# One decoder layer on eight cores: both gates ahead of the second keys, and the cache pages gathered early

## Chip, cores and metric

The program runs on one Trainium2 chip, on 8 cores at once, with the same program and other data on each core. The metric is device time in microseconds of the slowest core. Engines are TensorE (PE), VectorE (DVE), ScalarE (ACT), GpSimd (POOL) and SyncE (SP), which only issues DMAs here. Each engine takes its instructions in the order in which they are written.

## What is computed

One layer of a decoder serves a prompt of 512 tokens and 8 samples of 4 tokens with the same weights. A core owns 64 prompt tokens and one sample, and computes the keys and values of all prompt tokens itself.

```python
h  = rmsnorm(x);  z = h @ w_in     # [q_fox|k_fox|v_fox|f_fox|q_dsw|k_dsw|v_dsw|g_fox|g_dsw]
A  = fox attention:  logit = q.k/8 + sum of log sigmoid(f) between key and query, causal
     (samples: over 8 gathered cache pages of 128 keys, then 4 new keys)
B  = dilated window attention, qk-norm and rotary (samples: over 640 rows of a window buffer)
m  = sigmoid(g_fox) * (A @ w_o_fox) + sigmoid(g_dsw) * (B @ w_o_dsw)
x  = x + m @ w_out
x  = x + (silu(u @ w_gate) * (u @ w_up)) @ w_down,   u = rmsnorm(x)   # hidden 2816
```

## The kernel before, in words

The weights come in *units* of 128 x 2048 floats (1 MB), loaded by SyncE in one fixed order into 8 *ring places*, later also into 8 further places where finished data lay. `place_of(n)` gives the place of unit n. SyncE waits until the last product that uses a place's former unit is done (`wait_unit_used`), then issues the load. A wait holds up all loads behind it.

TensorE works through the list `JOBS`: per branch (0 forgetting, 1 dilated) four key tiles `("k", i)`, the samples' value product `("vg", br)`, the own queries `("q", br)`, four value tiles `("v", br, t)`, and between the branches gate A `("g", 0)` and the sums over log gates `("ft",)`, `("c",)`. Jobs alternate between two pairs of PSUM banks; a job waits until the job two before it has been copied (`main_used`).

Key and value products have three passes: ScalarE rounds a weight unit (`round_w`, to `w_rounded`), VectorE subtracts to get the rest (`rest_w`, over the raw unit), and the products are rounded x rounded, rest x rounded, rounded x rest of x. `round_w(q)` and `rest_w(q)` exist for q = 0 to 7, two halves for each of first keys, first values, second keys, second values. Queries, gates and all later products take the weights as they are. `mean(r)` and `rstd(r)` give the inverse norm of each key and query tile.

After the jobs comes attention of the own prompt tokens, 8 head pairs in a software pipeline over TensorE, VectorE and ScalarE. Gate B's product is spread over this pipeline and what follows as a filler. Then come the samples' scores for both branches, their softmax, the transposed probabilities, the sample outputs, the output products (`wo` units 20 to 23), the merge, `w_out` (`wx`, 24 to 27), and the feed forward part: 24 gate and up units (`ff`) and 11 down units (`dn`).

The 8 cache pages of the samples (0.53 MB each) are gathered by GpSimd with indirect DMAs into the space of x, after the last value tile. From their log gates GpSimd forms prefix sums, which TensorE needs at lines 1074 to 1077. `win_k` and `win_v` are copies of the window buffers from DRAM to DRAM (2 MB each) on SyncE's queue.

Of the kernel before, what the change touches and what calls it, by code (L numbers as in the profile page):

```python
# [19 lines left out]
D, TP, DB, DS = 1024, 512, 8, 4  # L20
HD, H = 64, 8
# [18 lines left out]
KF, QF, VF, GA, KDW, QDW, VDW, GB = range(8)  # L40
# [20 lines left out]
EXTRA = 8  # L61

# [15 lines left out]
def program(nc, x, late, win, wo, wx, ff, dn, par, cst1, cst2, csel, cpage, pages, table, dk, dv, sk, sv,  # L78
# [4 lines left out]
    with ctx:  # L83
# [63 lines left out]
        cache = at_("fox_pages", XA, [NPG, 2 * W + H])  # L147
# [21 lines left out]
        dvr = [at_(f"dsw_sample_values{c}", WA + NP * ND + c * W, [W]) for c in range(3)] + [put(f"dsw_sample_values{c}", [W]) for c in (3, 4)]  # L169

        RA = room(RING * UNIT)
        places = [RA + UNIT * s for s in range(RING)] + [KA + UNIT * s for s in range(4)] + [WA, WA + UNIT] + \
# [3 lines left out]
        def place_of(n):  # L176

            if n < U_FF:
                return n % RING
            e = (n - U_FF) % (RING + EXTRA)  # L180
            return RING + e if e < EXTRA else (U_WO + e - EXTRA) % RING
# [33 lines left out]
        negs = at_("minus_cumsum_sample", QA, [NPG, PAGE], part=NPG * H)  # L215
        negn = put("minus_cumsum_new", [DS], part=H)
        SF, SD = at_("fox_sample_probs", SA, [PAST + DS]), at_("dsw_sample_probs", SA + 1032, [ND + DS])
        PS = [at_("fox_sample_probs_T", SA + 2560, [NPG + 1, 32]), at_("dsw_sample_probs_T", SA + 2848, [NDW + 1, 32])]
        OS = at_("sample_out_rows", SA + 1704, [2, 128])
# [10 lines left out]
        def pair(b):  # L230
# [27 lines left out]
        gbs_ps, gb_ps, gbs_ok = sem("gate_b_smp_in_psum"), sem("gate_b_steps_done"), sem("gate_b_smp_copied")  # L258
        gs_ok, mo_ps, m_ok, mt_ps, mt_ok, h_ps, h_ok, ht_ps, un_ok, hsq_ok, hms_ps, hln_ok, hrs_ok = [sem("merge_" + s) for s in (
            "gates_sigmoid", "parts_in_psum", "ready", "T_in_psum", "T_copied", "out_in_psum", "residual_ready", "residual_T_in_psum", "normed", "squared",  # L260
# [6 lines left out]
        class Steps:  # L267
# [8 lines left out]
            def wait(self):  # L276
# [4 lines left out]
        JOBS = ([("k", i) for i in range(4)] + [("vg", 0), ("q", 0), ("r",), ("f",), ("vt", 0)] + V_TILES[0] + [("ft",), ("g", 0), ("c",)] +  # L281
                [("k", i) for i in range(4, 8)] + [("vg", 1), ("q", 1), ("vt", 1)] + V_TILES[1])
# [66 lines left out]
        def _(sp):  # L349
            def unit(n):  # L350
# [5 lines left out]
                elif n >= U_FF:  # L356
                    sp.wait_ge(o_ps, 2 * NP)
                    sp.wait_ge(kN_ok, 1)
                    sp.wait_ge(kv_stored, 16 * 2)
# [996 lines left out]
```

## Time and profile before

| | |
|---|---|
| median of 3 runs | 343.02 us (341.83 to 375.91) |
| profiled execution | 340.78 us |
| its span, slowest core (3) | 338.9 us |
| spans of all cores | 335.3 to 338.9 us |
| TensorE busy | 301.7 us (89%) |
| DMA | 80.81 MB, mean 238 GB/s |

The profiled execution's own time is 1.9 us above the span of its slowest core, and 2.2 us below the median. Times in the rows count from the start of the span. In a row of a timeline, the brackets at the end give how long the engine stood idle before it and who released it; "issue" means that no cause is recorded.

### The profile page before, as it was taken

Reading aid. Unit: us, or ns where it says so; the run is one execution under the profiler, and the core shown is the slowest. Engines: PE = TensorE matmul, PEld = TensorE weight load, DVE = VectorE, ACT = ScalarE, POOL = GpSimd, SP = SyncE. Lnnn points to the kernel's source line nnn. Section 1 sums busy time; section 2 is a strip of 40 time slices with the busy share of each in tenths; the row PEclk is TensorE's granted clock in tenths of the full one; section 3 lists DMA queues with packets and bytes.
Section 4 is the critical chain, followed back from the end, with each engine's and each line's share of the span. In section 5 each row is a group of like instructions: output and inputs, shape, how many; then the busy total and the mean of one; then the engine's idle time right before and its main releaser. Section 6 shows DMA issues by size and latency. Waiting matters only on the chain.

```text
span 338.9 us, 6749 instructions; the slowest of 8 cores (335.3 to 338.9 us)
## 1 busy us (share of the span) xinstructions
PE 301.7 (89%) x3033; PEld 195.8 (58%) x3033; DVE 99.1 (29%) x171; ACT 114.0 (34%) x178; POOL 24.8 (7%) x47
## 2 busy tenths in 40 slices
PE   0498997499999999599969999999999999999686
PEld 0298977278649996378623653533433343447686
DVE  0796116510041487850110632112300200202000
ACT  2756778431412377842102641330220200101000
POOL 3134100010000000001271000000000000000000
PEclk9999999989999999899987999999999999999999
DMA  6999947930057706790299999999999999999911
GB/s 146 318 334 328 324 139 231 268 123 2 19 228 229 271 0 223 183 332 8 27 173 294 320 339 345 335 341 336 329 345 317 314 319 288 318 348 314 343 47 37
DMA packets 14240, 80.81 MB, mean 238 GB/s; under 512 B 2774, under 2 KB 3222, under 8 KB 6978
## 3 DMA queue, kind: packets, MB, share of 16 engines
q1 hardware_dynamic: 11314, 75.19, 68.8%
q0 software_dynamic: 1184, 4.23, 4.6%
q10 hardware_dynamic: 1712, 0.94, 1.8%
q8 instruction: 24, 0.39, 0.5%
q14 instruction: 6, 0.05, 0.1%
HBM read 79.52 MB, written 5.02 MB: 249 GB/s over the span
## 4 chain that ended last, share of the span: by engine, by line
PE 81%; DVE 7%; ACT 4%; issue 4%; DMA 4%; SPq 0%; ACTq 0%; DVEq 0%
PE psum L913 20%; PE psum L992 14%; PE psum L919 12%; PE psum L936 12%; PE psum L861 9%; DMA unit_place<-win 4%; PE psum L880 2%; DVE w_rest L657 2%; PE psum L906 2%; ACT w_rounded L476 2%; PE psum L1088 1%; PE psum L1069 1%; PE psum L1153 1%; PE psum L1004 1%; PE psum L1131 1%
## 5 line engine op out<-in xcount | busy, mean ns | idle before, releaser
L913 PE MATMUL psum<-unit_place,normed 128*64 128x512 f32 (+1 forms) x192 | 40.4, 563 | 0.0
L657 DVE TENSOR_TENSOR w_rest<-unit_place,w_rounded 128x2048 fp32r<-128x2048 f32 x8 | 18.3, 2290 | 28.0 <-ACT w_rounded L476 28.0
L861 PE MATMUL psum<-hidden,unit_place 128*64 128x68 f32 x704 | 21.8, 223 | 4.2 <-issue 4.2
L913 PEld LDWEIGHTS psum<-unit_place,normed 128*64 128x64 f32 x192 | 12.9, 136 | 21.7 <-issue 21.7
L992 PE MATMUL psum<-w_rounded,x_rounded 128*128 128x512 f32 x64 | 18.6, 438 | 6.5 <-ACT logf_abs L528 3.6
L861 PEld LDWEIGHTS psum<-hidden,unit_place 128*64 128x64 f32 x704 | 21.2, 137 | 4.9 <-issue 4.9
L919 PE MATMUL psum<-unit_place,normed 128*32 128x256 f32 x352 | 23.2, 382 | 0.0
L936 PE MATMUL psum<-x_rounded,w_rounded 128*128 128x258 f32 x128 | 19.3, 307 | 1.9 <-ACT w_rounded L476 1.9
L919 PEld LDWEIGHTS psum<-unit_place,normed 128*32 128x32 f32 x352 | 11.1, 109 | 15.2 <-issue 8.9
L936 PEld LDWEIGHTS psum<-x_rounded,w_rounded 128*128 128x128 f32 x128 | 17.7, 206 | 3.6 <-ACT w_rounded L476 3.1
L992 PEld LDWEIGHTS psum<-w_rounded,x_rounded 128*128 128x128 f32 x64 | 13.0, 206 | 11.4 <-ACT logf_abs L528 4.5
L848 DVE SCALAR_TENSOR_TENSOR ffn_rows<-psum,rstd,ffn_rows 128x512 f32<-128x512 f32 (+1 forms) x3 | 2.1, 706 | 58.9 <-ACT ffn_rows L632 58.9
L936 PE MATMUL psum<-x_rounded,w_rest 128*128 128x258 f32 x128 | 17.1, 284 | 0.9 <-DVE w_rest L657 0.9
L992 PE MATMUL psum<-w_rest,x_rounded 128*128 128x512 f32 x64 | 17.3, 415 | 0.0
L520 ACT ACTIVATE values<-psum,x_rstd_by_token 128x512 f32<-128x512 f32 x8 | 5.5, 688 | 34.7 <-PE psum L992 34.7
L936 PE MATMUL psum<-x_rest,w_rounded 128*128 128x258 f32 x128 | 17.1, 283 | 0.0
L936 PEld LDWEIGHTS psum<-x_rounded,w_rest 128*128 128x128 f32 x128 | 16.1, 189 | 1.1 <-DVE w_rest L657 1.1
L913 PE MATMUL psum<-unit_place,x_own_normed 128*64 128x512 f32 x64 | 16.2, 635 | 0.4 <-ACT values L520 0.4
L992 PE MATMUL psum<-w_rounded,x_rest 128*128 128x512 f32 x64 | 16.2, 395 | 0.0
L936 PEld LDWEIGHTS psum<-x_rest,w_rounded 128*128 128x128 f32 x128 | 16.1, 189 | 0.0
L476 ACT CAST w_rounded<-unit_place 128x2048 fp32r<-128x2048 f32 x8 | 15.1, 1898 | 2.7 <-DMA unit_place<-win 2.7
L992 PEld LDWEIGHTS psum<-w_rest,x_rounded 128*128 128x128 f32 x64 | 13.2, 206 | 3.3
(257 smaller groups left out, 401.7 us busy)
## 6 DMA issues: line engine op xcount, KB each, us to landing
unit_place<-win SPq DMA_DIRECT2D x20, 1024.0 KB, 12.2
unit_place<-ff SPq DMA_DIRECT2D x16, 1024.0 KB, 21.2
unit_place<-dn SPq DMA_DIRECT2D x11, 1024.0 KB, 26.4
unit_place<-ff SPq DMA_DIRECT2D x8, 768.0 KB, 23.6
unit_place<-wo SPq DMA_DIRECT2D x4, 1024.0 KB, 12.8
unit_place<-wx SPq DMA_DIRECT2D x4, 1024.0 KB, 16.7
x_whole<-x SPq DMA_DIRECT2D x4, 516.0 KB, 11.4
win_k<-sk SPq DMA_DIRECT2D x1, 2040.0 KB, 18.8
```

Source lines behind the costliest of these rows:

```text
L476: nc.scalar.copy(wh[:, q % 2], ring_raw[place_of(n)]).then_inc(wh_ok, 1)
L520: nc.scalar.activation(vr[:, br, t], bank[b], ACT.Copy, scale=rxT[:, t:t + 1]).then_inc(main_used, 1)
L657: V.tensor_tensor(ring_rest[s], ring_raw[s], wh[:, q % 2].bitcast(f32), ALU.subtract).then_inc(wl_ok, 1)
L861: i = mm(out[g:g + 64], w_[:, g:g + 64], x_, start=start, stop=stop, **kw)
L880: i = mm(score_bank(n), QB[:, n], kT[:, n, 0:TP], start=True, stop=(n >= NP))
L906: i = mm(bank[4 + hf][:, 0:n], headw, sq[r % 2][:, hf * HN:hf * HN + n], start=True, stop=True)
L913: i = mm(out[64 * h:64 * h + 64, 0:n], x_[:, 0:OWN], w_[:, n * h:n * h + n], start=first, stop=last)
L919: i = mm(out[32 * j:32 * j + 32, 0:256], x_[:, S0:OW], w_[:, 256 * j:256 * j + 256], start=first, stop=last, skip_group_check=True)
L936: i = mm(bank[bank_of(j) + hf][:, 0:HN], w_part((KF, KDW)[br], k)[a][:, m * 128:m * 128 + 128], xpart[e][:, k, hf * HN:hf * HN + HN], star ...
L992: i = mm(bank[b], xpart[e][:, k, t * 128:t * 128 + 128], w_part(blk[br], k)[a], start=(n == 0 and k == 0), stop=(n == 2 and k == KT - 1))
L1004: i = mm(bank[b][g:g + 32], xo[:, k, S0:OW], w_whole(n0 + k // 4, k % 4), start=(k < 4), stop=(k >= 4), skip_group_check=True)
L1069: i = nc.tensor.transpose(bank[3 + m % 2][:, c * 128:c * 128 + 128], P[m % 3][:, c * 128:c * 128 + 128], ident)
```

## The change

1. Gate B becomes a job `("g", 1)` right behind the sums over log gates, and the dilated queries `("q", 1)` follow it; both now stand ahead of the second keys. The filler matmuls in the prompt attention are gone. ScalarE applies the sigmoid at the copy.
2. The units are renumbered (gate B 10 to 13, dilated queries 14 and 15, second keys 16 and 17, second values 18 and 19), and their places come from a table. Units 12 and 13 replace the first values' units, 14 to 17 those of gate A, 18 and 19 those of the dilated queries. `win_v` moves ahead of unit 14.
3. GpSimd gathers the pages when gate B is done, into ring places 2 to 5 (seven pages) and over `dsw_sample_values` 3 and 4 (the last). Those two rows of values are loaded after the samples' forgetting output.
4. The first two value tiles are one piece, `value_pair`, which takes the first weight half of both tiles before the second half, and waits for each half by itself.
5. The page sums follow the second `value_pair`; the samples' forgetting scores stand between value tiles 2 and 3, the transposed probabilities behind tile 3, the output behind the first three prompt scores. The dilated sample part stays behind the prompt attention, now mixed with the output products.

```diff
-BLOCK_COL = [W, 0, 2 * W, G0, KVF + W, KVF, KVF + 2 * W, G0 + D]
-U_OF = [0, 2, 4, 6, 10, 12, 14, 16]
+BLOCK_COL = [W, 0, 2 * W, G0, G0 + D, KVF, KVF + W, KVF + 2 * W]
+U_OF = [0, 2, 4, 6, 10, 14, 16, 18]
...
-        JOBS = ([("k", i) for i in range(4)] + [("vg", 0), ("q", 0), ("r",), ("f",), ("vt", 0)] + V_TILES[0] + [("ft",), ("g", 0), ("c",)] +
-                [("k", i) for i in range(4, 8)] + [("vg", 1), ("q", 1), ("vt", 1)] + V_TILES[1])
+        JOBS = ([("k", i) for i in range(4)] + [("vg", 0), ("q", 0), ("r",), ("f",), ("vt", 0)] + V_TILES[0] + [("ft",), ("g", 0), ("c",), ("g", 1), ("q", 1)] +
+                [("k", i) for i in range(4, 8)] + [("vg", 1)] + V_TILES[1][0:2] + [("vt", 1)] + V_TILES[1][2:])
...
-            for n in range(RING + 4, U_WO + 2):
+            unit(12)
+            unit(13)
+            sp.dma_start(win_v, sv[DS:PAST]).then_inc(win_stored, 16)
+            for n in range(14, U_WO + 2):
                 unit(n)
-            sp.dma_start(win_v, sv[DS:PAST]).then_inc(win_stored, 16)
             wait_block_used(sp, VDW)
-            sp.wait_ge(cache_in[NPG // 2 - 1], 16)
             sp.dma_start(dkT, dk).then_inc(dsw_in, 16)
-            for c in range(NDW):
+            for c in range(3):
+                sp.dma_start(dvr[c], dv[c]).then_inc(dsw_in, 16)
+            sp.wait_ge(so_ps, 1)
+            for c in range(3, NDW):
                 sp.dma_start(dvr[c], dv[c]).then_inc(dsw_in, 16)
...
-            wait_block_used(pool, VDW)
+            wait_block_used(pool, GB)
             for n in range(NPG):
-                pool.indirect_dma_start(out=cache[:, n, :], out_offset=None, in_=table,
+                pool.indirect_dma_start(out=page[n], out_offset=None, in_=table,
...
+            def value_pair(br, h):
+
+                j = job_no[("v", br, 0)]
+                for a in range(2):
+                    pe.wait_ge((wh_ok, wl_ok)[a], 4 * br + 3 + h)
+                    for t in range(2):
+                        if h + a == 0:
+                            pe.wait_ge(main_used, j - 1 + t)
+                        for e in range(2 - a):
+                            for k in range(4 * h, 4 * h + 4):
+                                i = mm(bank[bank_of(j + t)], xpart[e][:, k, t * 128:t * 128 + 128], w_part((VF, VDW)[br], k)[a],
+                                       start=(h + a + e == 0 and k == 0), stop=(h + a == 2 and k == KT - 1))
+                        if h + a == 2:
+                            i.then_inc(main_ps, 1)
```

SyncE's queue from the first window copy on, before. The units named `win` here are, in order, those with numbers 12 to 19; `main_product` is the count of finished jobs:

```order
L390 DMA win_k<-sk 32x16320
L374 DMA unit_place_106<-win 128x2048 [waits main_product]
L374 DMA unit_place_107<-win 128x2048 [waits main_product]
L374 DMA unit_place_108<-win 128x2048 [waits main_product]
...
L374 DMA unit_place_107<-wo 128x2048 [waits main_product]
L393 DMA win_v<-sv 32x16320
L396 DMA dsw_sample_keys<-dk 128x2560 [waits page_in3,main_product]
```

The same place now; the two loads into places 103 and 104 ahead of 109 and 110 are the second keys:

```order
L396 DMA win_k<-sk 32x16320
L380 DMA unit_place_107<-win 128x2048 [waits main_product]
L380 DMA unit_place_108<-win 128x2048 [waits main_product]
L399 DMA win_v<-sv 32x16320
L380 DMA unit_place_109<-win 128x2048 [waits main_product]
L380 DMA unit_place_110<-win 128x2048 [waits main_product]
L380 DMA unit_place_103<-win 128x2048 [waits main_product]
L380 DMA unit_place_104<-win 128x2048 [waits main_product]
```

`win_v` has moved ahead of the queries' and the second keys' units.

TensorE behind the sums over log gates, before; the sums are the `logf_tile_sums` rows, and `x_rounded` with `w_rounded` is the first pass of the second keys:

```order
L1037 MATMUL psum<-consts_masks,logf_tile_sums 8x128
L936 MATMUL psum<-x_rounded,w_rounded 128x258 [waits w_rest_ready,main_copied]
L936 MATMUL psum<-x_rounded,w_rounded 128x258 x15
L936 MATMUL psum<-x_rounded,w_rest_96 128x258 x8
L936 MATMUL psum<-x_rounded,w_rest_97 128x258 x8
```

Now (the rows between, left out, are the rest of gate B and of the queries):

```order
L1143 MATMUL psum<-consts_masks,logf_tile_sums 8x128
L938 MATMUL psum<-unit_place_105,x_own_normed 64x512 [waits w_in2,main_copied]
...
L886 MATMUL psum<-x_own_normed,unit_place_109 64x68 [waits w_in7,w_in6,main_copied]
...
L961 MATMUL psum<-x_rounded,w_rounded 128x258 [waits w_rest_ready,main_copied]
L961 MATMUL psum<-x_rounded,w_rounded 128x258 x15
```

Gate B and the dilated queries have come between the sums and the second keys.

TensorE at the end of the value tiles, now: the samples' forgetting scores (lines 1004 to 1014) stand between two value tiles (line 1098):

```order
L1098 MATMUL psum<-w_rounded,x_rest 128x512 x8
L1004 MATMUL psum<-minus_cumsum_sample,consts_page_rows 128x512 [waits new_keys_copied,sample_cumsum_copied,query_blocks_ready]
L1008 MATMUL psum<-fox_pages,sample_query_blocks 32x512 x4
...
L1014 MATMUL psum<-sample_new_keys,sample_query_blocks 32x4 x4
L1098 MATMUL psum<-w_rounded,x_rounded 128x512 [waits main_copied]
```

They stood behind the whole prompt attention before.

## Rows read from the trace of the kernel before

**Rows 1.** The page, core 3: span, busy times, DMA rate in 40 slices, chain.

```profile
span 338.9 us, 6749 instructions; the slowest of 8 cores (335.3 to 338.9 us)
PE 301.7 (89%) x3033; PEld 195.8 (58%) x3033; DVE 99.1 (29%) x171; ACT 114.0 (34%) x178; POOL 24.8 (7%) x47
...
GB/s 146 318 334 328 324 139 231 268 123 2 19 228 229 271 0 223 183 332 8 27 173 294 320 339 345 335 341 336 329 345 317 314 319 288 318 348 314 343 47 37
...
PE 81%; DVE 7%; ACT 4%; issue 4%; DMA 4%; SPq 0%; ACTq 0%; DVEq 0%
```

**Rows 2.** The chain in order of time, core 3: start, us, what.

```profile
54.83 1.79 ACT w_rounded L476
...
65.94 24.14 PE psum L992 x96
...
90.84 7.09 PE psum L913 x32
97.93 3.59 PE psum L919 x64
...
103.04 11.76 PE psum L936 x96
...
128.99 1.85 PE psum L1004 x16
...
149.29 16.71 PE psum L992 x72
...
231.41 0.43 DVE merge_parts_smp L811
```

**Rows 3.** Timeline of TensorE, core 3: start, us, instruction, idle before.

```profile
136.21 0.28 PE L861 MATMUL psum<-x_own_normed,unit_place 128*64 128x68 f32 x2 [1.43 <-issue]
...
141.47 3.29 PE L992 MATMUL psum<-w_rounded,x_rounded 128*128 128x512 f32 x8 [2.96 <-DVE w_rest L657]
...
170.19 3.43 PE L919 MATMUL psum<-unit_place,x_own_normed 128*32 128x256 f32 x46
...
184.58 0.66 PE L1069 MATMUL psum<-consts_first,probs 128*128 128x128 f32 x4
...
202.89 1.12 PE L1099 MATMUL psum<-minus_cumsum_sample,consts_page_rows 64*128 64x512 f32 x2
```

**Rows 4.** Core 5: its last gather and the page sums, by the timelines.

```profile
176.00 1.05 POOL L453 DMA_INDIRECT fox_pages<-table,page_rows  x1 [0.27 <-issue]
...
195.49 0.69 PE L1074 MATMUL psum<-consts_masks,logf_pages 128*64 128x128 f32 x2 [5.71 <-POOL logf_pages L462]
```

**Rows 5.** Busy time of the engines in stretches, granted clock, DMA share, GB/s.

```profile
103.50:117.80 14.30, 14.30 (x118) 14.18 (x118) 4.21 (x7) 3.53 (x6) 0.00 (x0) 1.00 0.86 294
187.40:194.20 6.80, 6.80 (x79) 4.44 (x76) 4.53 (x18) 4.44 (x13) 0.20 (x1) 1.00 1.00 320
...
326.00:336.00 10.00, 10.00 (x342) 9.96 (x338) 0.00 (x0) 0.39 (x1) 0.00 (x0) 1.00 0.02 5
...
66.90:70.30 3.40, 3.40 (x10) 2.65 (x9) 0.93 (x2) 3.36 (x6) 0.00 (x0) 0.50 0.92 288
```

**Rows 6.** Timeline of SyncE's issues, core 3.

```profile
90.10 0.81 SPq L374 DMA_DIRECT2D unit_place<-win  x2
...
101.58 3.50 SPq L374 DMA_DIRECT2D unit_place<-win  x4
...
183.32 0.34 SPq L396 DMA_DIRECT2D dsw_sample_keys<-dk  x1
```

**Rows 7.** The page, DMA issues: KB, us from issue to landing.

```profile
win_k<-sk SPq DMA_DIRECT2D x1, 2040.0 KB, 18.8
```

**Rows 8.** Timeline of GpSimd, core 3: the first gather.

```profile
166.88 1.06 POOL L453 DMA_INDIRECT fox_pages<-table,page_rows  x1 [11.83 <-PE psum L992]
```

**Rows 9.** Timelines of ScalarE and VectorE: rounding and rest of the second keys.

```profile
90.69 3.69 ACT L476 CAST w_rounded<-unit_place 128x2048 fp32r<-128x2048 f32 x2
...
95.10 2.28 DVE L657 TENSOR_TENSOR w_rest<-unit_place,w_rounded 128x2048 fp32r<-128x2048 f32 x1
```

More of the change, by code:

```diff
@@ L798, in _ @@
             V.tensor_scalar(snm[:, 1:2], smd[:, 2:3], -1.0, None, ALU.mult).then_inc(sm_ok, 1)
-            dve.wait_ge(se_ok, 2)
-            step.done(V.tensor_tensor(ssm[:, 3:4], ssm[:, 0:1], ssm[:, 1:2], ALU.add))
-            step.wait()
-            for br in range(2):
-                if br:
-                    dve.wait_ge(se_ok, 3)
-                V.reciprocal(sri[:, br:br + 1], ssm[:, 3 - br:4 - br]).then_inc(sr_ok, 1)
-            def merge(br, dst, src, gate, parts):
-                dve.wait_ge(mo_ps, parts)
-                step.done(V.tensor_tensor(dst, src, gate, ALU.mult))
-            dve.wait_ge(gs_ok, 1)
-            merge(0, m_p[:, 0], bank[0], zp[:, 0], 1)
-            merge(0, m_s[:, 0], bank[2][:, 0:256], zs[:, 0], 2)
+            merge(0, m_p[:, 0], bank[7], zp[:, 0], 1)
+            dve.wait_ge(se_ok, 3)
+            V.reciprocal(sri[:, 1:2], ssm[:, 2:3]).then_inc(sr_ok, 1)
+            merge(0, m_s[:, 0], bank[4][:, 0:256], zs[:, 0], 2)
             for i in range(2):
@@ new lines, in sample_turned @@
+            def sample_turned(br):
+                n, S = (NPG, NDW)[br], (SF, SD)[br]
+                at, new = ((2048, bank[3][0:DS, 128:256]), (0, bank[1][0:DS, 128:256]))[br]
+                pe.wait_ge(se_ok, br + 2)
+                if br == 0:
+                    pe.wait_ge(rs_ok, NNORM)
+                for ch in range(n):
+                    nc.tensor.transpose(psum[:, at + 128 * ch:at + 128 * ch + 128], S[:, 128 * ch:128 * ch + 128], ident)
+                nc.tensor.transpose(new, S[:, 128 * n:128 * n + DS], ident).then_inc(spT_ps, 1)
@@ new lines, in sample_out @@
+            def sample_out(br):
+                n = (NPG, NDW)[br]
+                pe.wait_ge(spT_ok, 2 * br + 2)
+                out = bank[(7, 2)[br]]
+                for ch in range(n):
+                    for c in range(NP):
+                        v = page[ch][:, W + 128 * c:W + 128 * c + 128] if br == 0 else dvr[ch][:, 128 * c:128 * c + 128]
+                        mm(out[32 * c:32 * c + 2 * DS, 0:128], PS[br][:, ch, 8 * c:8 * c + 8], v, start=(ch == 0), stop=False)
+                for c in range(NP):
+                    i = mm(out[32 * c:32 * c + 2 * DS, 0:128], PS[br][0:DS, n, 8 * c:8 * c + 8], vs[:, br, 128 * c:128 * c + 128], start=False, stop=True)
+                i.then_inc(so_ps, 1)
@@ new lines, in sample_out_turned, with branch_product @@
+            def sample_out_turned(br):
+                pe.wait_ge(os_ok, br + 1)
+                nc.tensor.transpose(bank[(7, 5)[br]][:, 128 - 128 * br:256 - 128 * br], OS[br], ident).then_inc(sot_ps, 1)
+            def branch_product(br, rows, out):
+                for k in range(NP):
+                    n = U_WO + 2 * br + k // 2
+                    wait_unit(pe, n)
+                    i = rows(out, A[:, NP * br + k], wide(n, k % 2), k == 0, k == NP - 1)
+                i.then_inc(mo_ps, 1)
```

326 lines of the change are left out of this document (172 added, 154 removed).

## Prediction

> **What bounds the kernel now.** First the page of the profile: TensorE is busy for 301.7 of 338.9 us, and the chain that ended last is TensorE for 81% [rows 1]. So time is won only where TensorE stands still. The profiled execution took 340.78 us, 1.9 us more than its span; the median of the runs shown is 343.02, 2.2 us above it. I work on the span and add at the end.
>
> Then the chain in order of time and TensorE's timeline, for the standstills. They are these. The chain runs through the second rounding of the value weights at 54.83 us and the tail of the gate logits to the first value matmul at 65.94 [rows 2]. On the dilated branch: 1.43 us without a recorded cause in the query product, and 2.96 us until the rest of the second value weights is there, at 141.47 [rows 3]. From 170.19 the 64 sample gate matmuls and the next 12 run until 184.58, where the same 64 had taken 3.59 us in the first gate [rows 2, 3]; 12 of the wide ones are 12/32 of 7.09 = 2.7 us. So 14.4 us passed for 6.3 us of work: 8.1 lost. Core 5 does not lose them there. It stands still for 5.71 us before the page sums, because the last of the eight page gathers, issued at 176.00, lands 18.87 us later [rows 4]. Both kinds of core end within 1 us of each other, so either way about 8 us are lost in this stage.
>
> Last the DMA queue, since the weights of the last stages stream at full rate from 183 us on: the final ten microseconds carry nothing (5 GB/s) [rows 5], so the stream ends near 326 us. The last of the eleven down units is needed some 2 us before TensorE's end at 336, at about 334. The stream has about 8 us to spare.
>
> **The change, part by part.** I follow core 3, with starts in its time.
>
> *Up to the second gate.* ScalarE rounds both halves of the first value weights straight after the fourth key, no longer between the query product and the third inverse norm. The chain had 1.79 us of that rounding [rows 2]; the copy of the sample values now stands behind both, so about half comes back. I take 1.0 us: the block of sums over log gates ends at 102.0 instead of 103.0. Gate sigmoids replace gate copies. The table load stands ahead of the wait and is hidden, and the sigmoid is done before the sums are; nothing.
>
> *Gate and queries moved ahead.* Gate B costs what gate A did, 7.09 + 3.59 = 10.7 us [rows 2]: 102.0 to 112.7. The dilated query product costs 5.7 us (128.99 + 1.85 to its last piece, which ends at 136.5 [rows 2, 3]). Both leave their old places, so moved work costs nothing by itself. What counts is whether their weights, and above all those of the second keys, are there.
>
> *The weights of the second keys.* Before, they were asked for during the first queries and were long there at 103.04. Now units 16 and 17 go into the two places of gate A's second half, and may only be asked for when gate A is done, at about 100.6 (before: the four units at 101.58 [rows 6]). Ahead of them on the same queue stand units 12 and 13, the window copy `win_v`, which the change moves forward to here, and 14 and 15. The copy with two units ahead of it is known from `win_k`: two units issued just ahead of it, and it landed 18.8 us after its own issue [rows 7]. Units 12 and 13 are issued at 89.2 (90.10 less 0.9 [rows 6]), so the three are through at about 108.8. Four units at 294 GB/s [rows 5] are 3.6 us each. Unit 15 lands at 115.5 (a little faster than 3.6, as nothing competes). The query product waits 2.8 us for it and ends at 121.2.
>
> Then the gather starts. GpSimd waits for gate B (112.7), and its first issue came 0.9 us after its condition, with packets some 3 us later [rows 8]: about 116.8. From there two queues share the engines. The nearest row is the stretch in which the last pages and the 1.31 MB of dilated keys ran together: 320 GB/s in all [rows 5], and the keys took that whole 6.8 us, 193 GB/s. Units 16 and 17 have 1.7 MB left at 116.8: 8.8 us, landing at 125.6. Without any sharing it would be 122, and with the gather's 4.2 MB wholly ahead 135.
>
> Behind unit 17 come one rounding (3.69/2 = 1.85) and one subtraction (2.28) [rows 9], with handovers 4.4 us: the keys start at 130.0. TensorE was free at 121.2. So a wait of 8.8 us, new, and nothing is queued that could fill it, since each engine's order is written out.
>
> *The second keys* took 103.04 to 128.99 [rows 2]. One more mean product (0.46) now lies among them. After its first long wait the array ran at half clock for 3.4 us [rows 5], which lost half of that, 1.7; I expect it again. The sample value product starts at 130.0 + 25.95 + 0.46 + 1.7 = 158.1.
>
> *From there to the last merge* (128.99 to 231.41 before, 102.4 us). I lay out the new order with the old durations. The first value half waits 0.9 us for its rounding, since the fourth key's square comes first, and 0.6 us for the copy of the sample values. Four value tiles are 4/3 of 16.71 = 22.3 us [rows 2]. The page sums and one small product are 1.6, the samples' forgetting scores 4.6 (202.89 to 207.4 [rows 3]). These need the pages. They land by about 145 (gather 4.2 MB, units 16 to 19 4.2 MB, at 320 GB/s 26 us from 116.8), 30 us before use, so the old wait is gone. Exponent and maximum lie beside the last value tile. Then turned probabilities 0.95, three scores 4.3, the samples' output 2.2 in the gap in which gate B used to stand, prompt attention 15.5 (without its gate matmuls, so with some 1.5 us of bare latency at its end), dilated samples 3.9, and the four output products with the sample tail among them 14.2. With the waits that is 74.7 us. It leaves out gate B and the queries, 16.4 us, that moved ahead; the rest of the difference, 102.4 - 74.7 - 16.4 = 11.3 us, is standstill that disappears: 8.1 + 2.96 + 1.43 and some small ones, less the new ones just named.
>
> **Sum on core 3:** -1.0 - 11.3 + 2.8 + 8.8 + 0.5 + 1.7 = +1.5 us. What follows the last merge is unchanged and bound by TensorE, if the stream keeps up. The dilated rows are asked for after the last value tile, 158.1 + 33.0 = 191.1 instead of 183.32 [rows 6], and the two last of them only after the samples' output. That is 7.8 us later and 1 us of gap, but the last 1.4 MB of pages no longer compete (4.4 us at 320 GB/s): 4.4 later. TensorE is 1.5 later, so 5 of the 8 us stay. The span goes to 340.4, the execution to 342.3, the median to 344.5; I say **344.4 us**.
>
> **Rivals.**
> *The key weights come in time.* Against it stand the window copy ahead of them and the gather beside them; for it, that units have come at well over 294 GB/s in short stretches (340 and more in several slices [rows 1]). If unit 17 lands at 118, the wait is 1.2 instead of 8.8 and the clock stays up: -7.6 - 1.7, net -7.8, 335 us. Chance 0.2. A milder form, 3 to 4 us better than forecast, is inside "no change".
> *The gather goes first.* If the pages push the weights behind them, unit 17 lands at 135 and the keys start near 139.7: 9.7 us more and another 1.7 of half clock, net +12.9, 356 us. It decides from a wait of 14.2 us on (5.4 more than forecast gives +6.9, the 2% mark). Against it is the row in which the keys got most of the rate. Chance 0.13.
> *The stream becomes the bound.* The end is set by DMA once the stream is 5 us later still than worked out, for instance because more gaps open while SyncE waits for the samples' output. Then 346 to 348, still inside 2%. Chance 0.1.
> *The pages do not come out of the way* (the change does nothing there): excluded nearly, 30 us of cover.
>
> **How the numbers follow.** 2% of 343 is 6.9 us, about what a measurement here tells from no change. Forecast and stream case together 0.64 within 2%; the first rival 0.2 and 0.02 of luck elsewhere faster; slower 0.14. The bounds of the one unknown cost, the share, are 122 and 135 for unit 17: -3.6 to +9.7 around the forecast. Together with 2 us of error in the layout, the range is 335 to 351.
>
> **What the new profile would show.** Right: TensorE idle 6 to 12 us ahead of the first key matmul of the second branch, released by the vector engine's subtraction, and that by a DMA; gate B followed by a wait of 2 to 4 us for the query weights; the page sums without a wait; the matmuls of the samples' forgetting attention back to back; dilated rows issued near 191. Wrong: key matmuls at 122 or sooner (the faster rival), page sums that wait, or idle TensorE in the last 60 us that is released by a DMA. I would also be wrong if the 8 us of lost time between 170 and 185 have a cause that moves with the gate matmuls rather than with the gather; then they appear again near 110 and the time is 8 us worse.

## The result, and the profile after

The changed kernel takes **354.38 us** (median of 4 runs, 353.03 to 355.71), where 344.4 was forecast with a range of 335 to 351. Against the kernel before on the same chip the ratio is 1.0335, 95% interval 1.0246 to 1.0424: it is slower. The profiled execution took 354.9 us. Executions that a lower clock on one die had lengthened are left out of all ratios, and of the times of experiments 5 to 7, where they were most.

This is the page of core 7, now the slowest, to be read beside [rows 1]. The busy time of TensorE is up from 301.7 to 306.4 us, the span from 338.9 to 353.0, and the chain, which had 4% DMA, has 11%.

```profile
span 353.0 us, 6774 instructions; the slowest of 8 cores (342.7 to 353.0 us)
PE 306.4 (87%) x3041; PEld 204.0 (58%) x3041; DVE 98.9 (28%) x171; ACT 113.1 (32%) x176; POOL 27.7 (8%) x49
...
GB/s 173 305 313 342 273 179 204 334 0 2 113 243 150 308 301 319 239 3 17 223 0 0 22 258 273 326 307 353 322 351 338 330 313 326 313 336 343 337 234 36
...
PE 76%; DMA 11%; ACT 5%; issue 3%; DVE 2%; ACTq 2%; SPq 0%
```

The spans by core have moved apart: 335.3 to 338.9 us before, 342.7 to 353.0 now. Core 3, on which the forecast was worked out, has become the fastest. Stage by stage (us, from TensorE's timelines; the first four are times from the start of the span, the last three are lengths):

| | forecast, core 3 | after, core 3 | after, core 7 | all cores after | all cores before |
|---|---|---|---|---|---|
| sums over log gates end | 102.0 | 102.4 | 105.0 | 102.4 to 105.0 | 100.2 to 104.2 |
| dilated queries start | 115.5 | 116.6 | 123.0 | 116.6 to 123.0 | - |
| second keys start | 130.0 | 130.1 | 137.2 | 130.1 to 137.5 | 100.2 to 104.1 |
| sample value product starts | 158.1 | 156.5 | 165.4 | 156.5 to 165.7 | 126.2 to 130.0 |
| from there to the last merge | 74.7 | 75.6 | 76.0 | 75.6 to 76.2 | 102 to 103.9 |
| merge to down product | 77.2 | 77.3 | 77.3 | 77.2 to 77.3 | 77.2 |
| down product to TensorE's end | 26.5 | 30.6 | 31.5 | 27.6 to 32.7 | 25.0 to 28.5 |

In the fifth line the forecast's 74.7 ends where VectorE begins the samples' merge (231.41 in [rows 2]), and the measured lengths end at TensorE's sum behind it, 0.9 us later. By the forecast's own mark core 3 took 74.7 and core 7 took 75.1.

Up to the down stage core 3 came out near what was written down for it, to 0.1 us at the keys. The other cores did not. But core 3 did not get there in the way that was forecast. TensorE's timeline on core 3, in the query product and at the first keys (start, us, instruction, idle before it and who released it):

```profile
116.62 3.48 PE L886 MATMUL psum<-x_own_normed,unit_place 128*64 128x68 f32 x55 [3.63 <-DMA unit_place<-win]
121.08 0.52 PE L886 MATMUL psum<-x_own_normed,unit_place 128*64 128x68 f32 x5 [0.98 <-issue]
...
125.50 3.69 PE L886 MATMUL psum<-x_own_normed,unit_place 128*64 128x68 f32 x60 [0.23 <-issue]
130.11 2.17 PE L961 MATMUL psum<-x_rounded,w_rounded 128*128 128x258 f32 x16 [0.92 <-DVE w_rest L685]
```

The query product took 12.6 us (116.6 to 129.2), not 5.7, with five stops that have no recorded cause, at a granted clock of 0.51. The keys then waited 0.92 us, not 8.8, and ran at full clock. The time of the keys was right, since it is set by unit 17; the wait in front of it was filled by something that had not been forecast. The same timeline on core 7:

```profile
66.76 2.05 PE L993 MATMUL psum<-w_rounded,x_rounded 128*128 128x512 f32 x4 [3.20 <-ACT logf_abs L571]
...
71.19 1.20 PE L993 MATMUL psum<-w_rounded,x_rounded 128*128 128x512 f32 x4 [1.01 <-ACT sample_new_values L567]
...
122.95 6.13 PE L886 MATMUL psum<-x_own_normed,unit_place 128*64 128x68 f32 x124 [5.87 <-DMA unit_place<-win]
130.76 0.34 PE L886 MATMUL psum<-x_own_normed,unit_place 128*64 128x68 f32 x4 [1.69 <-issue]
137.22 3.78 PE L961 MATMUL psum<-x_rounded,w_rounded 128*128 128x258 f32 x16 [6.12 <-DVE w_rest L685]
...
180.88 0.43 PE L1091 MATMUL psum<-consts_masks,logf_pages 128*64 128x128 f32 x2
```

Four things are to be seen. The first value product waits twice, the second time for the copy of the sample values. The queries wait 5.87 us for their weights and the keys 6.12 for the rest of theirs: 12.0 in all, where 2.8 + 8.8 were forecast. The page sums at 180.88 wait for nothing (no bracket); in [rows 4] they had waited 5.71. And the standstill of [rows 3] at 170 to 185 is gone from that place on every core.

It did not vanish everywhere, though. What stood in it in the kernel before were stops of the same kind, here on core 3:

```profile
174.53 0.39 PE L919 MATMUL psum<-unit_place,x_own_normed 128*32 128x256 f32 x1 [0.91 <-issue]
...
177.44 0.58 PE L919 MATMUL psum<-unit_place,x_own_normed 128*32 128x256 f32 x1 [1.00 <-issue]
```

Cores 0 to 3 of the kernel before had such rows of stops between 170 and 179 us, while their pages were gathered; in the changed kernel cores 0 and 3 have them between 121 and 126 us, again while the pages are gathered. They went with the gather and not with the gate matmuls. On core 3 they cost nothing only because the keys' weights came no sooner.

The chain of core 7 shows the wait for the keys' weights (start, us, what); it answers to [rows 2], where the keys at 103.04 followed the sums directly:

```profile
105.01 27.82 DMA unit_place<-win
132.85 1.91 ACT w_rounded L493
134.79 2.30 DVE w_rest L685
137.22 7.83 PE psum L961 x48
```

SyncE's issues on core 7, beside [rows 6], and then the rates of two stretches (columns as in [rows 5]). The copy ran from 101.1 to 114.9. All 16 DMA engines were busy (0.99), but moved 183 GB/s, where [rows 5] had 294 at 0.86. A landing is here the end of a transfer's last packet; unit 13 landed at 102.7.

```profile
92.05 0.82 SPq L380 DMA_DIRECT2D unit_place<-win  x2
92.91 0.52 SPq L399 DMA_DIRECT2D win_v<-sv  x1
103.53 28.64 SPq L380 DMA_DIRECT2D unit_place<-win  x6
...
198.78 0.33 SPq L403 DMA_DIRECT2D dsw_sample_keys<-dk  x1
```

```profile
101.10:114.90 13.80, 13.80 (x160) 6.57 (x155) 0.68 (x1) 2.03 (x4) 0.00 (x0) 1.00 0.99 183
125.10:132.20 7.10, 4.32 (x96) 4.07 (x92) 2.29 (x1) 1.90 (x1) 3.06 (x4) 0.82 0.99 298
```

The second of these is the landing of unit 17 beside the gather: 7.1 us for one unit.

The last stage, core 7 after and then core 7 before. The product of 704 matmuls is the same. It stops, with no recorded cause, after 151 of them, and then each time that some 128 more matmuls are done (105 + 17 and 6 of another product between them; 127): three times after the change, twice before, and never in the last 304 or 421.

```profile
318.67 4.71 PE L886 MATMUL psum<-hidden,unit_place 128*64 128x68 f32 x151
325.38 4.93 PE L886 MATMUL psum<-hidden,unit_place 128*64 128x68 f32 x105 [1.99 <-issue]
...
332.56 4.00 PE L886 MATMUL psum<-hidden,unit_place 128*64 128x68 f32 x127 [0.88 <-issue]
339.51 10.73 PE L886 MATMUL psum<-hidden,unit_place 128*64 128x68 f32 x304 [2.94 <-issue]
```

```profile
308.60 5.01 PE L861 MATMUL psum<-hidden,unit_place 128*64 128x68 f32 x161
316.25 3.06 PE L861 MATMUL psum<-hidden,unit_place 128*64 128x68 f32 x95 [2.64 <-issue]
...
322.45 12.65 PE L861 MATMUL psum<-hidden,unit_place 128*64 128x68 f32 x421 [1.47 <-issue]
```

The weight stream ended at 323.4 us on core 7 before, 14.8 us into this stage, and at 344.7 after, 26 us into it.

### The profile page after: what moved, and what is told of

It is laid out like the page before. It is cut to its first block, busy times and chain, and to the rows that moved or that the text cites. A ratio compares the mean times of both kernels' runs of the same rounds, so it can differ in the third digit from the quotient of the medians.

```text
span 353.0 us, 6774 instructions; the slowest of 8 cores (342.7 to 353.0 us)
## 1 busy us (share of the span) xinstructions
PE 306.4 (87%) x3041; PEld 204.0 (58%) x3041; DVE 98.9 (28%) x171; ACT 113.1 (32%) x176; POOL 27.7 (8%) x49
## 4 chain that ended last, share of the span: by engine, by line
PE 76%; DMA 11%; ACT 5%; issue 3%; DVE 2%; ACTq 2%; SPq 0%
PE psum L938 17%; PE psum L961 15%; DMA unit_place<-win 11%; PE psum L944 9%; PE psum L886 8%; PE psum L1098 6%; PE psum L993 5%; ACT w_rounded L493 2%; PE psum L931 2%; PE psum L905 1%; PE psum L1126 1%; PE psum L1184 1%; PE psum L1211 1%; PE psum L1174 1%; PE psum L1193 1%
## 5 line engine op out<-in xcount | busy, mean ns | idle before, releaser
L886 PE MATMUL psum<-hidden,unit_place 128*64 128x68 f32 x704 | 25.1, 239 | 5.8 <-issue 5.8
L886 PEld LDWEIGHTS psum<-hidden,unit_place 128*64 128x64 f32 x704 | 24.5, 152 | 6.7 <-issue 6.7
L961 PE MATMUL psum<-x_rounded,w_rounded 128*128 128x258 f32 x128 | 21.3, 328 | 8.1 <-DVE w_rest L685 6.1
L961 PEld LDWEIGHTS psum<-x_rounded,w_rounded 128*128 128x128 f32 x128 | 19.4, 224 | 9.7 <-issue 6.2
L886 PE MATMUL psum<-x_own_normed,unit_place 128*64 128x68 f32 x256 | 10.7, 255 | 10.5 <-DMA unit_place<-win 5.9
L961 PE MATMUL psum<-x_rest,w_rounded 128*128 128x258 f32 x128 | 17.4, 286 | 0.0
L961 PEld LDWEIGHTS psum<-x_rounded,w_rest 128*128 128x128 f32 x128 | 17.2, 202 | 0.0
L886 PEld LDWEIGHTS psum<-x_own_normed,unit_place 128*64 128x64 f32 x256 | 10.2, 167 | 12.0 <-issue 12.0
L938 PE MATMUL psum<-unit_place,x_own_normed 128*64 128x512 f32 x64 | 14.2, 595 | 0.4 <-ACT values L563 0.4
L993 PE MATMUL psum<-w_rounded,x_rounded 128*128 128x512 f32 x32 | 10.2, 444 | 4.9 <-ACT logf_abs L571 3.2
L893 PE MATMUL psum<-consts_first 128*128 128x384 f32 x4 | 2.9, 887 | 11.0 <-DMA consts_first<-cst 11.0
```

What stands on the lines that cost most here:

```text
L886: i = mm(out[g:g + 64], w_[:, g:g + 64], x_, start=start, stop=stop, **kw)
L938: i = mm(out[64 * h:64 * h + 64, 0:n], x_[:, 0:OWN], w_[:, n * h:n * h + n], start=first, stop=last)
L961: i = mm(bank[bank_of(j) + hf][:, 0:HN], w_part((KF, KDW)[br], k)[a][:, m * 128:m * 128 + 128], xpart[e][:, k, hf * HN:hf * HN + HN], star ...
L993: i = mm(bank[bank_of(j + t)], xpart[e][:, k, t * 128:t * 128 + 128], w_part((VF, VDW)[br], k)[a], start=(h + a + e == 0 and k == 0), stop ...
```

## The experiments

Theory A was that the window copy, moved ahead of the keys' weights, costs most of the 12 us of waiting; B that the gather beside them does; C that the time is lost in the down stage. The first four kernels ran on one chip, where the kernel before took 342.58 us.

**1. The window copy behind unit 19.**

```diff
-unit(12); unit(13)
+for n in range(12, U_WO): unit(n)
 sp.dma_start(win_v, sv[DS:PAST]).then_inc(win_stored, 16)
-for n in range(14, U_WO + 2): unit(n)
+for n in range(U_WO, U_WO + 2): unit(n)
```

> The changed kernel with one transfer moved: the copy of the window values (win_v) is issued behind unit 19, no longer between units 13 and 14. In the changed kernel's trace of core 7, unit 13 lands at 102.7 us, the copy ends at 114.9, units 15 and 17 land at 121.4 and 132.2, and the second keys start at 137.2. Theory A (the keys wait for their weights, and most of that wait is the copy ahead of them on the queue): the units come up to 12.2 us earlier, but 16 and 17 can be asked for only when gate A is done, near 102; unit 17 then lands near 118 to 120, before the gather has started. The query product follows gate B without its 5.9 us wait, the keys start at 122 to 124 on core 7, and the sample merge comes 12 to 14 us earlier on every core. The copy then falls beside the gather, whose pages have 33 us to spare. Execution 341 to 344, ratio to the kernel before 0.99 to 1.00. Theory B (the gather's share of the engines is the delay, and the copy has cover): units 14 and 15 come earlier, but 17 stays near 130, since whatever is asked for after 118 shares with the gather; execution 350 to 353. Theory C (the extra time is made in the down stage, by weights that stream later): the merge is earlier, but the end moves by less than half of that; execution 348 or more.

Measured: 343.87 us, ratio 1.0038 (1.0013 to 1.0063). The queries follow gate B without a wait for weights, and the keys start at 119.3 to 125.1. On core 7 unit 17 lands at 112.7 instead of 132.2, on core 0 at 120.4 instead of 126.3. TensorE's timeline, core 7, then core 0:

```profile
119.35 2.16 PE L961 MATMUL psum<-x_rounded,w_rounded 128*128 128x258 f32 x16 [1.24 <-DVE w_rest L685]
```

```profile
125.11 3.78 PE L961 MATMUL psum<-x_rounded,w_rounded 128*128 128x258 f32 x16 [5.27 <-DVE w_rest L685]
```

By the ratios, 1.0335 and 1.0038, some ten of the twelve lost microseconds hang on where one copy is issued. The down stage stays long, though, at 28.7 to 34.1 us, so C holds for a part.

**2. The gather held until unit 17 has landed.** `wait_unit(pool, U_OF[KDW] + 1)` ahead of the first gather.

> The changed kernel with one wait added: GpSimd does not begin to gather the pages before unit 17, the last of the second key weights, has landed. In the changed kernel's trace of core 7 the gather's packets start at 122.5, and unit 16 lands at 125.1, unit 17 at 132.2 (7.1 us for a unit, where units without a rival took 3.4 to 3.7). Theory A (the copy of the window values ahead is the larger part): unit 17 lands 3.5 us earlier, near 128.7, the keys start 3 to 4 us earlier, the gather runs from about 131 to 156, still 24 us before the page sums at 180.9; execution 350 to 352. Theory B (the gather's share is the main cause): units 14 to 17 all come earlier, the keys start 8 us or more earlier, execution 346 or less. On core 3, whose unit 17 landed at 125.2, as forecast, it is 2 to 3 us either way.

Measured: 352.18 us, ratio 1.0280 (1.0241 to 1.0320), at the upper end of A. On core 7 units 15, 16 and 17 land at 115.9, 119.3 and 123.4, so unit 17 took 4.1 us instead of 7.1. And no core has the row of stops in the query product, at most one stop there. On core 3, which had lost the most to it, the 128 matmuls now run in one piece, at a granted clock of 0.57:

```profile
116.04 6.77 PE L887 MATMUL psum<-x_own_normed,unit_place 128*64 128x68 f32 x128 [3.35 <-DMA unit_place<-win]
```

One core has two stops in the key products instead, under its later gather. In run 3, where the gather is held too, there is no such row either; in run 1, where it is not held, four cores have it. So these stops hang on the gather. Why some cores have them and others not stays open.

**3. Both.**

> Both edits together: the copy of the window values behind unit 19, and the gather held until unit 17 has landed. Theory A: with the copy away unit 17 lands near 118, about when the gather would start anyway, so the second edit adds nothing: the same as the run with the copy alone moved, within 1 us (341 to 344). Theory B: the two add up, and only here do the keys start at 124 or sooner. Either way, if the time stays above 345 with keys that start before 125 on all cores, something behind the merge costs more than in the kernel before, and the down stage (27.6 to 32.7 us after the change, 25.0 to 28.5 before) is where to look.

Measured: 344.56 us, ratio 1.0066 (1.0041 to 1.0092): nothing on top of the copy alone. For the time of the whole, the gather costs only because the copy had pushed the weights into its time.

**4. The first two value tiles one after the other again.** In the first branch the two tiles of `value_pair` are written as in the kernel before.

> The changed kernel with the first branch's first two value tiles written one after the other, as in the kernel before, no longer interleaved piece by piece. In the changed kernel the pair needs both its banks at once, and the second bank is free only when ScalarE has copied the sample values out of it (core 7: the copy at 70.68, the pair after it at 71.19); the stretch from the first value matmul to the forgetting gates' turn is 25.1 to 27.5 us on the cores, 24.0 before. Theory P (the pair is why the first half is late): that stretch goes back to 24 to 24.5, the log-gate sums end 1 to 3 us earlier, units 16 and 17 are asked for that much earlier, and the execution is 1 to 3 us shorter, 351.5 to 353.5. Theory Q (the half clock of that stretch, not the pair, made the difference, or the keys' weights hide it): the stretch shortens, but the second keys start within 0.7 us of where they did, and the execution is the same within 1 us.

Measured: 352.89 us, ratio 1.0313 (1.0292 to 1.0334), whose interval lies in that of the changed kernel. The stretch is 23.8 to 25.3 us instead of 25.1 to 27.5, so P holds for the stage; the time alone can't tell P from Q.

**5 to 7. The stream brought forward.** The edit that they share, beside the late window copy:

```diff
-sp.wait_ge(so_ps, 1)
-for c in range(3, NDW): sp.dma_start(dvr[c], dv[c])
-sp.wait_ge(qk_ok, NNORM)
 for n in range(U_WO + 2, U_WX): unit(n)
+sp.wait_ge(qk_ok, NNORM)
 sp.dma_start(lt, late)
+sp.wait_ge(so_ps, 1)
+for c in range(3, NDW): sp.dma_start(dvr[c], dv[c])
```

> Four edits on the changed kernel: the window copy behind unit 19 and the gather held until unit 17 has landed (as in the third run, which took 344.6 us), the turning of the sample values moved behind the first two value tiles, and the weight stream brought forward: the last two output-product units and the late constants are issued before SyncE waits for the samples' output, the last two tiles of the dilated values' rows after it. In the third run the first value stretch took 25.1 to 27.6 us and the down stage 29.6 to 32.4, with the stream's end 22 to 26 us into that stage. Theory S (the down stage is longer because the weight stream still runs in it): the stream ends 4 to 7 us earlier, the down stage goes to 26 to 29 us, and the execution is 338 to 340. Theory N (the down stage is longer for another reason, the half clock for one): it stays at 30 to 32, and only the first value stretch's 1 to 2 us are won: 343.

> Two edits on the changed kernel: the window copy behind unit 19 (alone it took 343.9 us, with down stages of 28.7 to 34.1 us), and the weight stream brought forward as in the run beside this one. It shows the stream's edit alone against that run. Theory S: stream's end 4 to 7 us earlier (318 to 325 instead of 323.6 to 331.4), the down stage 3 to 4 us shorter, execution 340 to 341. Theory N: the down stage stays at 30 to 33 us and the time within 1 us of 343.9.

> The run beside this one (window copy behind unit 19, stream brought forward) with the first branch's first two value tiles one after the other, as in the kernel before. Where the pair stood alone in question, the stretch went from 25.1 to 27.5 us to 23.8 to 25.2, and the execution from 354.4 to 352.9. If that holds with the other waits gone, this run is 1 to 2 us below the one with the two edits; if units 16 and 17 set the start of the second keys, it is the same within 0.5, except through their earlier request, which waits for gate A.

Measured: the stream's edit with the copy alone 342.17 to 344.32 us in four runs, with the tiles 340.69 and 341.54, the combination 340.63 in one. The first missed its 340 to 341, the combination its 338 to 340. The one kept execution of the kernel before on this chip took 340.83 us, so none of the three is shown to beat it. The down stage did get shorter (26.7 to 31.2 us instead of 28.7 to 34.1), but in the first of them the stretch ahead of the last merge grew on four cores from 75.7 to between 76.7 and 80.5. In the run with the tiles, core 4:

```profile
210.83 1.92 PE L1201 MATMUL psum<-dsw_sample_keys,sample_query_blocks 128*32 128x512 f32 x2 [3.32 <-DMA dsw_sample_values<-dv]
```

Two tiles of dilated values now stood behind 2.6 MB of weights and constants, and TensorE waited for them. In a queue with one order what is brought forward pushes back what is needed sooner.

**8 and 10. Half of the down weights left out**, first on the kernel with the late window copy, then on the kernel before:

```diff
+if n >= U_DN:
+    sp.dma_start(unit_2d[s][:, 0:UNIT // 2], src[:, 0:UNIT // 2]).then_inc(w_in[s], 16)
```

> The window copy behind unit 19, and of every down unit only the first half is loaded (5.8 MB of weights are left out, the products use what stands in the place; the matmuls are the same in number and shape). Without half of the stream's last eleven units the stream ends some 15 us earlier, within 10 us of the down stage's start. Theory S (TensorE stands still in the down stage for lack of instructions, whose loads compete with the weight stream): the down stage goes from 28.7 to 34.1 us to 23 to 26, each stall without a recorded cause of 2 to 3 us falls under 1 us, and the execution is 334 to 338. Theory N (the stalls and the half clock have nothing to do with the stream): it stays at 30 us or more.

> The kernel before, with only the first half of every down unit loaded (5.8 MB of weights are left out, the products use what stands in the place). In the changed kernel with the window copy moved, the same edit took the down stage from 28.7 to 34.1 us to 21.9 to 26.3, and the time from 343.9 to 334.3. Theory S (a running weight stream slows TensorE's instruction loads, in both kernels, and the changed one only has more of the stream in its last stage): here too the down stage goes to about 23.5, but from 25.0 to 28.5, so only 2 to 4 us are won: 338.5 to 341. Theory R (the down stage of the changed kernel is disturbed by something that the kernel before does not have): the kernel before stays within 1 us of its own down stage, 342 to 343.

Measured: 334.32 us, and 338.63 us for the kernel before with the edit (its ratio to the one without is 0.9866, 0.9827 to 0.9904). The down stage takes 21.9 us on all cores of the kernel before, 21.9 to 26.3 with the late copy. Core 3 of the kernel before, with half the weights: busy times and rates of that stage (columns as in [rows 5]), and what the queues carried in it:

```profile
305.40:327.30 21.90, 21.89 (x710) 21.50 (x709) 1.74 (x4) 0.95 (x3) 0.00 (x0) 1.00 0.02 4
```

```profile
DMA packets 6, 0.10 MB, mean 4 GB/s; under 512 B 0, under 2 KB 0, under 8 KB 0
...
q8 instruction: 6, 0.10, 1.9%
```

The same two views of core 7 after the change:

```profile
318.70:350.20 31.50, 25.68 (x710) 24.96 (x709) 1.72 (x4) 0.95 (x3) 0.00 (x0) 0.89 0.71 246
```

```profile
q1 hardware_dynamic: 1063, 7.66, 69.9%
q8 instruction: 6, 0.10, 1.1%
```

So the 704 matmuls take 21.9 us when only instructions are on the queues, and 31.5 when 7.66 MB of weights are too. Six packets of instructions, 16 KB each, come in this stage either way. The Trainium skill ("Runtime: NRT & Kernel Launch", Instruction fetch mechanics) says that instructions are loaded in 16 KiB blocks of 256, over a DMA queue of the engine's own, and that crossing a block is mostly hidden. The sizes agree: 128 matmuls and their 128 weight loads are a block, and the stops are 128 matmuls apart. That it is hidden holds at 4 GB/s (21.89 of 21.90 us busy) and not at 246. That the stream makes the stage long is shown by leaving half of it out; that it does so through the loads of instructions is read from these rows, and was not varied by itself. After two of the stops the granted clock fell too: the mean of the stage is 0.89 here and 1.00 in the row of core 3 above.

**9 and 11. A better order.** The window copy behind unit 19; one output unit ahead of SyncE's wait and one behind it; and the turning of the sample values (`("vt", 0)`) behind the first two value tiles. The second of these kernels has the first two tiles one after the other as well.

```diff
-... ("r",), ("f",), ("vt", 0)] + V_TILES[0] + [("ft",), ...
+... ("r",), ("f",)] + V_TILES[0][0:2] + [("vt", 0)] + V_TILES[0][2:] + [("ft",), ...
```

> Three edits on the changed kernel: the window copy behind unit 19; the turning of the sample values behind the first two value tiles; and one unit of the output product's weights (of the two that wait) issued before SyncE's wait for the samples' output, the other behind it as before. The runs with both units ahead of that wait gained 2 to 3 us in the down stage, and on half of the cores lost 1 to 6 us of it at the dilated samples, whose last value rows had come behind 2.6 MB more (core 4: 18.96 us from issue to landing, a wait of 3.32 us). If the order of those rows was the price, the stretch from the sample value product to the last merge is 75.7 to 76 on all cores here, the down stage 29 to 31 (28.7 to 34.1 with the window copy alone), and the log-gate sums end at 100 to 102.5 (101.3 to 105.4). Then the time is 339 to 341, and the ratio to the kernel before 0.990 to 0.997. If the first value stretch is not shortened by the moved turning, or the second keys are set by units 16 and 17 all the same, it is 342 to 343.5.

> The same three edits, and the first two value tiles of the first branch one after the other, as in the kernel before. With the turning of the sample values out of the way, the pair's second bank is free when it starts, so the two orders should be the same within 0.5 us if the sample values' bank was all that the pair lost by; if the interleaved pair costs something by itself (its first tile's copy starts a tile later), this one is 1 us faster.

Measured: 340.35 us, ratio 0.9924 (0.9884 to 0.9964), as expected; and 336.31 us, ratio **0.9799 (0.9763 to 0.9834)**, so faster than both kernels, though the interval reaches to both sides of 2%. It is 4 us below the first of the two, where at most 1 us was expected. My mistake was to think that the pair lost only by the sample values' bank. It takes both banks at once, whoever filled them last. With `("vt", 0)` out of the way the second bank is that of the log gates. Core 5, first with the pair, then tile by tile:

```profile
61.38 1.10 PE L993 MATMUL psum<-w_rounded,x_rest 128*128 128x512 f32 x4
65.16 1.20 PE L993 MATMUL psum<-w_rounded,x_rounded 128*128 128x512 f32 x4 [2.67 <-ACT logf_abs L571]
```

```profile
61.91 0.62 PE L931 MATMUL psum<-qk_squared,consts_first 128*128 128x272 f32 x2
62.17 2.21 PE L1088 MATMUL psum<-w_rounded,x_rounded 128*128 128x512 f32 x8
```

Tile by tile, a whole tile of 5.8 us runs while ScalarE is still at the log gates.

**12. These two first-stage edits alone on the changed kernel.**

> The changed kernel with the two edits of its first stage alone: the turning of the sample values behind the first two value tiles, and these two one after the other. The window copy and the weight stream are as in the changed kernel (354.4 us). With the other edits the log-gate sums ended at 95.8 to 98.9 us with both, 99.6 to 103.0 with the first alone, and 102.4 to 105.0 in the changed kernel. Theory F (the first stage's loss goes through to the end, as units 12 to 17 are asked for that much earlier): all of it moves by 5 to 7 us, the second keys start at 124 to 130 instead of 130 to 137.5, and the execution is 347.5 to 350. Theory W (the window copy sets the second keys whatever is ahead): the keys start less than 3 us earlier, and the execution is 351.5 or more.

Measured: 345.13 us, ratio 1.0125 (1.0090 to 1.0160). Theory F, and more than it asked: the sums end at 95.0 to 97.9, the keys start at 121.3 to 128.5. What the first stage wins goes through to the end, with the copy still ahead of the keys' weights. These two edits take 0.021 off the ratio and the copy alone 0.030; the second kernel of the section above, which has both and the moved output unit, is 0.054 below the changed kernel. So the two prices about add up.

## Why the prediction was wrong, point by point

- **Standstills that vanish, -11.3: right for the stretch to the last merge**, which on core 3 took the 74.7 us of the forecast. The terms listed for it add up to 71.1 only; the sample value product, a mean product and the turning of the sample values were left out of the list, not of the 74.7. The pages were there 30 us before use. That the lost 8 us go with the gather fits runs 1 to 3. That they disappear was wrong on cores 0 and 3, where such stops came back in the query product.
- **First rounding, -1.0, "the block of sums over log gates ends at 102.0": wrong.** It ended at 102.4 to 105.0. On core 3 the first value product did start 1.8 us earlier (64.16 for 65.94), but its stretch took 25.2 us instead of 24.1. In the first branch item 4 of the change stands in the sum at nothing; that `value_pair` claims two PSUM banks at once was costed for the second branch alone, at 0.6 us. By run 4 the pair takes 1 to 2 us of its stretch; by runs 9 and 11 it took 4 us of the whole with the turning moved.
- **"The three are through at about 108.8": the step that failed most.** On core 3 they were through at 105.5, on core 7 at 114.9. The copy was sized from one landing of `win_k` [rows 7], on one core, and the cores were not compared: `win_k` took 15.8 to 21.2 us on the eight cores of the kernel before, from issue to landing, and `win_v` 17.4 to 23.4 after the change. Taking it out of the way (experiment 1) brought the ratio from 1.0335 to 1.0038.
- **Unit 17 at 125.6, keys at 130.0: right on core 3 only** (125.2 and 130.1), and the time is that of the slowest core. Core 7 had 132.2 and 137.2. On core 3 it is in part luck. The gather's packets began at 119.1 and not at 116.8, and from there the weights moved at 112 GB/s (0.68 MB in 6.1 us), not at 193; the two errors cancelled, as more of the weights was in by then. "TensorE was free at 121.2" was wrong: it was free at 129.2.
- **The share beside the gather** was taken as 193 GB/s for the weights. From the gather's start at 122.5 on core 7 to 132.2 the weights' queue carried 1.57 MB and the gather's 1.38 MB: 162 GB/s. That is 53% of the whole for the weights; on the other cores it was 41% (core 3) to 62% (cores 0 and 6), so the row's 60% was near on most cores. The Trainium skill ("DMA: Bandwidth & Descriptors", Queues, rings and completion order) says that each engine goes round its rings packet by packet; my estimate from it, one piece against one, was two thirds for the larger pieces, which no core reached. In run 2 the sharing was worth about 2 us.
- **Half clock, +1.7: right on six cores.** There the first 16 matmuls of the keys took 3.78 us, and on core 7 the keys' stretch took 28.2 us for a forecast of 28.1. On core 3, for which it was written, they took 2.17 at full clock, and the sample value product started at 156.5, not 158.1. Not forecast was that the wait ahead of the queries brings the lower clock too.
- **"What follows the last merge is unchanged": wrong.** I gave the stream 8 us of slack and asked only when the last unit is needed. On core 3 the stream ended 6.3 us later than before (332.2 for 325.9), forecast 4.4. No unit came late, and still the stage took up to 32.7 us instead of 25.0 to 28.5, because a stream that still runs slows TensorE in it (runs 8 and 10).
- **The rivals.** "The gather goes first" named 356 us and came nearest in time, but not in mechanism: holding the gather back won about 2 us, and the copy ahead of the weights did what I had given to it.

On the slowest core the forecast span was 340.4 and came to 353.0. Of these 12.6 us, 7.7 had come together when VectorE began the samples' merge (240.5 for 232.8), and 4.9 came behind it.

## What to carry to other kernels

When work is moved forward, first list what stands ahead of it on its DMA queue; a copy that nobody waits for belongs behind every load that somebody does. Work such a sum out on the core that is served last, not on the one that the page shows. And slack of a stream at its last use isn't free: here the running stream cost TensorE some 10 us of a stage, with no late weight in it. Last, a forecast that hits a time can still have its parts wrong: read each wait in the new profile, and not only where the stage ends.

## What the runs showed of the hardware that I had not expected

**TensorE stops in a row of small matmuls while GpSimd's gather runs**, with no recorded cause: a few matmuls, a stop of 0.2 to 1.1 us, and so on for 4 to 9 us, on four cores of the kernel before and two of the changed one, in products of 68 or 256 columns. With the gather held back (runs 2 and 3) no core has it in the query product. What makes the stops is not shown.

**Neighbours disturb each other by their copies.** From the end of the first branch's value tiles, when units 12 and 13 are asked for, to the landing of unit 13, in the changed kernel, by pairs of cores:

```
pair     first of the two        second
0, 1     core 0  89.8   7.9 us   core 1  90.1  11.3 us
2, 3     core 3  89.3   7.2 us   core 2  91.8  12.2 us
4, 5     core 4  90.5   7.3 us   core 5  91.6  11.4 us
6, 7     core 6  91.7   8.2 us   core 7  92.0  10.7 us
```

In each pair the core that comes later pays 2.5 to 5 us more, even where it is 0.3 us later; in runs 2 and 4 it is the same in all eight pairs. With the copy behind unit 19 the landing takes 7.1 to 9.8 us, and the later core pays 0.1 to 2.1 us more. The Trainium skill ("Trainium Architecture — The Big Picture", What's actually on the chip) says that the cores 0 and 1, 2 and 3 and so on share one stack of memory, which fits; no run here put the copies of two neighbours apart. The three slowest cores, 1, 5 and 7, are each the later of a pair, and core 3, on which I had worked, is the earlier of its own.

**The copy itself** moved its 2.09 MB in about 10 us on core 3 and 14 on core 7, and nothing that was queued behind it passed it: units asked for at 103.53 on core 7 began to arrive only at 113.
